# A feed-forward pair of blocks with seven sub-products: another variant of them, and other tiles that use it

### What is the reference?

```python
def swiglu(x, w_gate, w_up, w_down):
    return (jax.nn.silu(x @ w_gate) * (x @ w_up)) @ w_down

def layer_forward(x, conv_buf, lru_h, pool_buf, mem_k, mem_v, pos0, p):
    x = x + 0.5 * swiglu(rmsnorm(x, p['ffn1_norm']), p['ffn1_w_gate'], p['ffn1_w_up'], p['ffn1_w_down'])
    h = rmsnorm(x, p['mix_norm'])
    proj = h @ p['w_in']
    ...
    x = x + jnp.concatenate([y_lru, y_pool], axis=-1) @ p['w_out']
    x = x + cross_attend(rmsnorm(x, p['xattn_norm']), mem_k, mem_v, p['xattn_wq'], p['xattn_wo'])
    x = x + 0.5 * swiglu(rmsnorm(x, p['ffn2_norm']), p['ffn2_w_gate'], p['ffn2_w_up'], p['ffn2_w_down'])
    return x, conv_buf, lru_h, pool_buf
```

### Which lines change?

The seven products are those of another variant: four sums of weights and four of inputs (before: five and five), of which two are made from another sum. Four of the products (1, 6, 7, 4) are now added one after another into the same PSUM bank, and products 5 and 3 share another; ScalarE copies banks out after products 1, 5 and 6, and VectorE adds a kept copy to a bank three times per tile (before: copies after 2 and 5, and five such operations). Tiles with even and with odd numbers form two strands that may run abreast. The sums and copies lie elsewhere: those of f1 for A in the buffer `R`, and what lay there (the memory's input, keys and values) in the part of `xT` that B0 and B1 fill later; B0 and B1 are loaded once the memory's work is done, and the history is fetched into `R` at the end of that stage. The f tiles done so are now 4 to 21 in f1 for A (before: 4 to 14) and 2 to 14 in f2 for B (before: 2 to 21). In the last third of f2 for B all tiles are therefore done plainly, 16 matmuls for each block, in the order B0, S, B1, each block with its down-projection.

```diff
-SEVEN = {("f1", "A"): range(4, 15), ("f2", "B"): range(2, 22)}
+SEVEN = {("f1", "A"): range(4, 22), ("f2", "B"): range(2, 15)}
+USE = {1: 5, 2: 6, 3: 7, 4: 3}
...
-    C.memT = r(0, 2048).rearrange("p (c m) -> p c m", c=8)
...
+    half = lambda off, n: C.xT[:, 8192 + off:8192 + off + n]
+    halfb = lambda off, n: half(off, n // 2).bitcast(BF16)
+    C.memT = half(0, 2048).rearrange("p (c m) -> p c m", c=8)
+    C.mT = halfb(2048, 2048).rearrange("p (c m) -> p c m", c=8)
+    C.msq = halfb(3072, 2048).rearrange("p (c m) -> p c m", c=8)
+    C.kst = half(4096, 2048).rearrange("p (c m) -> p c m", c=8)
+    C.kT, C.vT = (halfb(1024 * i, 2048).rearrange("p (c m) -> p c m", c=8) for i in range(2))
     def quarter(t):
         return t.bitcast(BF16).rearrange("p (k t) -> p k t", k=4)
 
-    x = lambda off, n: C.xT[:, off:off + n]
...
+    flat = lambda t: t[:].bitcast(F32)
+    even = lambda t: t.rearrange("p (c t) -> p c t", c=8)
+    C.sums = {("f1", "A"): [quarter(r(1024 * i, 1024)) for i in range(4)],
+              ("f2", "B"): [quarter(r(1024 * i, 1024)) for i in range(4)]}
+    C.wsum = {("f1", "A"): [r(4096 + 256 * i, 256).bitcast(BF16) for i in range(8)],
+              ("f2", "B"): [r(4096 + 256 * i, 256).bitcast(BF16) for i in range(12)]}
+    C.stage = {("f1", "A"): [even(r(6144 + 512 * i, 512)) for i in range(3)] + [even(C.RS[:, 512 * i:512 * i + 512]) for i in range(3)] + [flat(C.qS), flat(C.oS)],
+               ("f2", "B"): [even(C.RS[:, 512 * i:512 * i + 512]) for i in range(4)] + [flat(C.qS), flat(C.oS), even(r(7168, 512))]}
+    C.fold = [halfb(o, 2048).rearrange("p (c m) -> p c m", c=8) for o in (3072, 6144)]
...
+    def weight(self, F, f, i, key):
+        C, T = self.C, self.T
+        w, u = C.slabs[T.slabs[key][0]], T.units.get((F, f, i))
+        if i in (11, 12, 21, 22):
+            o = {21: 0, 22: 512, 11: 1024, 12: 1536}[i]
+            return w[:, o:o + 512]
+        return C.wsum[F][u]
+
+    def total(self, F, i):
+        C, T = self.C, self.T
+        return C.sums[F][i - 1]
...
-    def product(self, F, t, fl, m, key, wi, slot, pair):
...
+    def product(self, F, t, fl, m, key, slot, pair):
+
+        C, f = self.C, THIRDS[t][0] + fl
+        c0, c1 = FCOL[pair[0]], FCOL[pair[1]]
+        b11, b21, b22 = C.hF[:, 0:4, c0:c0 + 512], C.hF[:, 4:8, c0:c0 + 512], C.hF[:, 4:8, c1:c1 + 512]
+        w = lambda i: self.weight(F, f, i, key)
+        if m == 1:
+            self.slab(key)
+            left, right, seen = w(11), b11, ("h", pair[2], 3)
+        elif m == 2:
+            left, right, seen = w(12), b21, ("h", pair[2], 3)
+        elif m == 3:
+            left, right, seen = w(4), b22, ("h", pair[3], 3)
+            self.pe.wait_ge(*self.ev("wsum", F, f, 4))
+            self.pe.wait_ge(*self.ev("kept", F, t, fl, 5))
+        elif m == 4:
+            left, right, seen = w(22), self.total(F, 4), ("hsum", F, 4)
+            self.pe.wait_ge(*self.ev("c22", F, t, fl))
         elif m == 5:
-            left, right = sums(1), lambda k: high(c1, k)
...
+            left, right, seen = w(1), self.total(F, 1), ("hsum", F, 1)
+            self.pe.wait_ge(*self.ev("wsum", F, f, 1))
         elif m == 6:
-            left, right = sums(2), total(1)
-            self.pe.wait_ge(*self.ev("c12", F, t, fl))
+            left, right, seen = w(2), self.total(F, 2), ("hsum", F, 2)
+            self.pe.wait_ge(*self.ev("wsum", F, f, 2))
+            self.pe.wait_ge(*self.ev("kept", F, t, fl, 1))
         else:
-            left, right = sums(3), total(2)
-            self.pe.wait_ge(*self.ev("kept", F, t, fl, 5))
+            left, right, seen = w(3), self.total(F, 3), ("hsum", F, 3)
+            self.pe.wait_ge(*self.ev("wsum", F, f, 3))
+            self.pe.wait_ge(*self.ev("kept", F, t, fl, 6))
         if f == SEVEN[F][0]:
-            self.pe.wait_ge(*self.ev(*{2: ("h", pair[2], 3), 5: ("h", pair[3], 3), 3: ("hsum", F, 3), 1: ("hsum", F, 0),
...
+            self.pe.wait_ge(*self.ev(*seen))
+        fresh = m in (1, 2, 5)
+        ps = self.room(slot) if fresh else C.psb[slot[0]]
         for k in range(4):
-            ins = self.pe.matmul(ps[:, :], left[:, 128 * k:128 * k + 128], right(k), start=(k == 0 and not more), stop=(k == 3), skip_group_check=more)
-        if more or m == 1:
+            ins = self.pe.matmul(ps[:, :], left[:, 128 * k:128 * k + 128], right[:, k, :], start=(k == 0 and fresh), stop=(k == 3), skip_group_check=not fresh)
+        if m in (2, 3, 4):
             ins.then_inc(*self.filled(slot, "m", F, t, fl, m))
         else:
             ins.then_inc(*self.up("part", "m", F, t, fl, m))
...
+    def weight_sum(self, F, f, i, key, fr):
+
+        e = self.dve
         e.wait_ge(*self.ev("slab", key))
         for k in fr:
             e.wait_ge(*self.ev(*k))
-        half = w.rearrange("p (a h c) -> p a h c", a=2, h=2)
...
+        left, right, op = {3: (11, 21, ALU.subtract), 2: (22, 3, ALU.subtract), 1: (21, 22, ALU.add), 4: (12, 2, ALU.subtract)}[i]
+        if i in (2, 4):
+            e.wait_ge(*self.ev("wsum", F, f, right))
+        e.tensor_tensor(self.weight(F, f, i, key), self.weight(F, f, left, key), self.weight(F, f, right, key), op).then_inc(*self.up("wsum", "wsum", F, f, i))
...
-        e.tensor_tensor(C.sums[F][i], left, right, op).then_inc(*self.up("hsum", "hsum", F, i))
+        if i in (2, 4):
+            e.wait_ge(*self.ev("hsum", F, {2: 3, 4: 2}[i]))
+        left, right, op = {1: (b12, b11, ALU.subtract), 3: (b22, b12, ALU.subtract), 2: (self.total(F, 3), b11, ALU.add), 4: (b21, self.total(F, 2), ALU.subtract)}[i]
+        e.tensor_tensor(self.total(F, i), left, right, op).then_inc(*self.up("hsum", "hsum", F, i))
+
+    def up_first(self, F, t, fl, slot, tile):
+        C, e = self.C, self.dve
+        e.wait_ge(*self.full(slot))
+        e.wait_ge(*self.ev("kept", F, t, fl, 1))
+        e.tensor_tensor(C.stage[F][tile], eight(C.psb[slot[0]][:, :]), C.stage[F][tile], ALU.add).then_inc(*self.taken(slot, "c11", F, t, fl))
+
+    def gate_second(self, F, t, fl, slot, tile):
+        C, e = self.C, self.dve
+        e.wait_ge(*self.ev("m", F, t, fl, 7))
+        e.wait_ge(*self.ev("kept", F, t, fl, 5))
+        e.tensor_tensor(C.stage[F][tile], eight(C.psb[slot[0]][:, :]), C.stage[F][tile], ALU.add).then_inc(*self.up("partial", "c22", F, t, fl))
...
-    def ffn_pair(F, pair, blocks, WS, stage):
+    def ffn_pair(F, pair, blocks, WS, stage, odd):
         b0, b1 = pair[0], pair[1]
         for t, (f0, nf) in enumerate(THIRDS):
             for fl in range(nf):
                 f = f0 + fl
-                if f not in SEVEN[F]:
+                if f not in SEVEN[F] or f % 2 != odd:
                     continue
                 key = (F, "gu", f)
                 rank = (5, PHASE[F], t, 0, fl, 0)
                 tiles, slots = {}, {}
                 evicted = (0, PHASE[F])
-                g = yield need(PE, ("slab", key), ("wsum", F, f), ("h", pair[2], 3), banks=("main", 1), rank=rank)
...
+                for m, bank, *keys in ((1, "a", ("h", pair[2], 3), *([("m", F, t, fl - 1, 1)] if fl and f - 1 in SEVEN[F] else ())), (2, "c"), (5, "e", ("hsum", F, 1), ("wsum", F, f, 1)), (6, "a", ("hsum", F, 2), ("wsum", F, f, 2), ("kept", F, t, fl, 1)),
+                                       (7, "a", ("hsum", F, 3), ("wsum", F, f, 3), ("kept", F, t, fl, 6)), (3, "e", ("h", pair[3], 3), ("wsum", F, f, 4), ("kept", F, t, fl, 5)),
+                                       (4, "a", ("hsum", F, 4), ("c22", F, t, fl))):
+                    g = yield need(PE, ("slab", key), *keys, banks=("main", 1) if m in (1, 5, 2) else None, rank=rank)
+                    if m in (1, 5, 2):
+                        slots[bank] = g.slots[0]
+                    E.product(F, t, fl, m, key, slots[bank], pair)
+                    for i, use in USE.items():
+                        if use == m and (F, f, i) in T.units:
+                            WS[F].give(T.units[F, f, i], ("m", F, t, fl, m))
+                    if m in (1, 5, 6):
+                        K.begin(keep(F, t, fl, m, slots[bank], stage, tiles), evicted)
+                    elif m == 2:
+                        K.begin(first_up(F, t, fl, slots, tiles), evicted)
+                    elif m == 7:
+                        K.begin(second_gate(F, t, fl, pair, slots, tiles, stage), evicted)
+                    elif m == 3:
+                        K.begin(second_up(F, t, fl, slots, tiles), evicted)
+                    else:
+                        K.begin(first_gate(F, t, fl, pair, slots, tiles, stage), evicted)
                 used[key] = used.get(key, 0) + 1
                 if used[key] == len(blocks) - 1:
                     spent(key, ("m", F, t, fl, 4))
-                yield need(PE, ("hsum", F, 1), ("c12", F, t, fl), rank=rank)
...
                 for b in (b0, b1):
-                    T.events["gu", F, t, fl, b] = T.events["m", F, t, fl, 7]
...
+                    T.events["gu", F, t, fl, b] = T.events["m", F, t, fl, 4]
```

(178 more changed lines are left out.)

22 lines of the change are left out of this document (removed).

### What did one profiled run look like?

How to read it: one execution, slowest core, us unless ns; L and a number is a source line. 1 busy time by engine, 2 the same in 40 slices (tenths; PEclk the granted TensorE clock), 3 DMA queues, 4 the chain that set the end, 5 groups by cost and what they waited for, 6 DMA issues and landing times.

```text
span 1332.9 us, 25159 instructions; the slowest of 8 cores (1326.0 to 1332.9 us)
## 1 busy us (share of the span) xinstructions
PE 1303.4 (98%) x7856; PEld 678.2 (51%) x7856; DVE 873.2 (66%) x1654; ACT 600.8 (45%) x1068; POOL 147.6 (11%) x311
## 2 busy tenths in 40 slices
PE   7999999999999999999999999999999999999995
PEld 2456655545446444555544456444554445555554
DVE  5685574467655766557677556757645688786777
ACT  3341550434864287434638725485344353031324
POOL 1111110001011100101010111111112000000000
PEclk8999999999999999999999999999999999999998
DMA  7899997527545654279697987979689854744203
GB/s 192 162 164 180 182 179 153 135 48 108 99 99 117 120 97 84 63 159 154 111 142 128 145 166 164 165 135 151 140 165 155 142 95 79 189 76 75 43 1 143
DMA packets 49326, 170.07 MB, mean 128 GB/s; under 512 B 5680, under 2 KB 9776, under 8 KB 48176
## 3 DMA queue, kind: packets, MB, share of 16 engines
q0 software_dynamic: 39600, 141.97, 62.3%
q1 hardware_dynamic: 9600, 26.50, 5.7%
HBM read 277.75 MB, written 15.87 MB: 220 GB/s over the span
## 4 chain that ended last, share of the span: by engine, by line
PE 94%; DMA 3%; DVE 1%; ACT 0%; issue 0%; SPq 0%; DVEq 0%; ACTq 0%; POOLq 0%
PE psb L353 49%; PE psb L402 23%; PE psb L447 14%; PE psb L576 4%; DMA xT<-x 2%; PE psb L374 2%; DVE xT L1062 1%; DMA R<-mem 1%; PE psb L619 1%; DMA slab<-f1gu 1%; PE psb L462 0%; PE psb L646 0%; PE psb L632 0%; DVE R L1069 0%; ACT R L722 0%
## 5 line engine op out<-in xcount | busy, mean ns | idle before, releaser
L353 PE MATMUL psb<-hF,slab 128*128 128x512 bf16 (+1 forms) x2368 | 426.8, 337 | 4.9 <-DMA slab<-f1gu 4.9
L402 PE MATMUL psb<-a,slab 128*128 128x512 bf16 (+1 forms) x1704 | 320.9, 346 | 0.0
L353 PEld LDWEIGHTS psb<-hF,slab 128*128 128x128 bf16 x2368 | 206.7, 98 | 213.4 <-issue 22.1
L402 PEld LDWEIGHTS psb<-a,slab 128*128 128x128 bf16 x1704 | 151.2, 98 | 154.5 <-issue 3.6
L1021 DVE SCALAR_TENSOR_TENSOR xT<-psb,xT 128x512 f32<-128x512 f32 (+1 forms) x232 | 138.0, 605 | 95.5 <-PE psb L402 94.0
L948 DVE TENSOR_TENSOR a<-sgt,psb 128x512 bf16<-128x512 f32 (+1 forms) x158 | 89.4, 573 | 125.2 <-PE psb L353 80.9
L681 ACT ACTIVATE sgt<-psb 128x512 f32<-128x512 f32 (+1 forms) x158 | 78.6, 506 | 173.2 <-PE psb L353 155.3
L353 PE MATMUL psb<-hM,slab 128*128 128x512 bf16 x384 | 84.8, 379 | 0.0
L681 ACT ACT_TABLE_LOAD x46 | 59.0, 1283 | 30.0 <-PE psb L353 20.5
L707 ACT ACTIVATE hM<-xT 128x512 bf16<-128x512 f32 (+1 forms) x68 | 37.5, 586 | 52.7 <-DVE xT L1021 44.8
L353 PEld LDWEIGHTS psb<-hM,slab 128*128 128x128 bf16 x384 | 37.5, 98 | 45.2
(11 more groups left out here) (254 smaller groups left out, 1662.4 us busy)
## 6 DMA issues: line engine op xcount, KB each, us to landing
slab<-f1gu POOLq DMA_DIRECT2D x44, 512.0 KB, 7.1
slab<-f2gu POOLq DMA_DIRECT2D x44, 512.0 KB, 7.4
slab<-win POOLq DMA_DIRECT2D x30, 512.0 KB, 7.8
slab<-wout POOLq DMA_DIRECT2D x20, 512.0 KB, 7.2
slab<-qk_s POOLq DMA_DIRECT2D x16, 512.0 KB, 3.5
slab<-vo_s POOLq DMA_DIRECT2D x16, 512.0 KB, 7.6
slab<-ck POOLq DMA_DIRECT2D x16, 512.0 KB, 7.1
slab<-cv POOLq DMA_DIRECT2D x16, 512.0 KB, 8.3
```

What stands on the lines that cost most here:

```text
L353: ins = self.pe.matmul(out, l, r, start=(i == 0), stop=(i == len(pairs) - 1))
L402: ins = self.pe.matmul(ps[:, 0:W], dw[:, d % 2, f, :], C.a[:, f, f0:f0 + W], start=(f == 0), stop=(f == nf - 1))
```

### How fast was the old version?

| | |
|---|---|
| time, median of 3 runs | 1334.46 us |
| time of the profiled execution | 1334.44 us |
| its span on the slowest core (core 3) | 1332.9 us |
| spans of the 8 cores | 1326.0 to 1332.9 us |
| TensorE busy | 1303.4 us, 98% |
| VectorE busy | 873.2 us, 66% |
| ScalarE busy | 600.8 us, 45% |
| GpSimd busy | 147.6 us, 11% |
| matmuls of the seven products (L447) | x868, counted over all their forms |

### Did it help?

The kernel needs nearly the same time, 0.37% more.

The changed kernel takes 1340.69 us against 1335.09 us (medians of 19 runs each); the ratio of the two is 1.0037, with a 95% interval of 1.0027 to 1.0048. It is slower by about 5 us. The medians take in some disturbed runs, which the ratio leaves out.

What follows compares the result with a forecast made beforehand. The prediction took TensorE to bound the kernel, with its work unchanged. From 1334.5 us it took 6 us off for the shorter end and added 1 us for the chained products: 1329.5 us, range 1322 to 1339.

Steps and rivals of the forecast that it cites:

- TensorE's work stays: Matmul count of the whole kernel: 31 tiles by sub-products before and after, the same seven products, so a term of 0.
- the end becomes 6 us shorter: After the last matmul: only B1's second half remains, so the span ends at 1326.8 for 1332.9 us, term -6 us.
- B0's norm queue behind B1's: End of the kernel before: B0's final norm queues behind B1's; 8 of its 512-wide gains, 5.4 us, follow the last matmul.
- the allowance of 1 us for the chained products: One-bank chain 1, 6, 7, 4, mostly first FFN: two alternating tiles cover most of each copy or addition; +1 us.
- The forecast's rival: All 31 tiles: each exposes one copy and its handoffs, about 1 us, giving 1359 us; no separate chance given.
- a lighter VectorE buys nothing: Last FFN: VectorE drops two of five PSUM additions per tile, but TensorE doesn't wait for it, so this alone gains nothing.

### Why was the prediction wrong?

The prediction was 1329.5 us, with a range of 1322 to 1339, and a faster kernel; the changed kernel took 1340.69 us, 0.37% more than before by the ratio.

**The main cause.** In the new variant four of the seven products are added one after another into one PSUM bank, with a copy by ScalarE or an addition by VectorE between them. The order of the changed kernel puts too little TensorE work between them, and TensorE stands still ahead of product 7 (mostly 0.15 us) and of product 4 (mostly 0.32 us): 9.1 us in all from 100 us on that the kernel before had not (5.3 in the first FFN, 3.8 in the last). This is more than the 6.8 us that the shorter end gives. With the same instructions, buffers and tiles, and only the order of the products moved so that more work lies between the steps of the chain, the kernel took 1328.5 us, 0.32% below the kernel before, and the gaps from 100 us on were down to 1.0 us. With the new variant but the tiles of before it was 0.4% slower, and the gaps had moved with the tiles.

**That TensorE's work stays** was right as a count: 31 tiles by sub-products before and after, and 7856 matmuls in both profiles.

**That the end becomes 6 us shorter** was right, and a little more came, 6.8 us. From the last down-projection to the end it was 16.4 us and is 9.65. With the old variant and only the last third plain it was 9.5 us, so the block order does it. The forecast had B0's norm queue behind B1's; in the trace B0's eight applications of the gains ran first, from 1316.98 to 1322.28 us, and held up B1's sixteen. After the change they are done before the last matmul. One thing was left out: with B1 alone at the end, its last multiplication of gate and up by VectorE (0.70 us) is covered by nothing, and TensorE stands still for 1.2 us ahead of the down-projection.

**The step that failed is the allowance of 1 us for the chained products**, on the ground that two tiles run alternately and cover most of each copy or addition. It measured 9.1 us. With the end (forecast -6, measured -6.8) and the handoff (put at nothing, measured 1.2) that makes +3.5 us, against some 4.9 us by the ratio. The forecast's rival, in which each of the 31 tiles exposes about 1 us, had named the mechanism; the size was in between, 4.2 us over 13 tiles or 0.32 us a tile in the last FFN, and 0.42 us a tile (8.4 us over 20) in the run with the tiles of before. The forecast took the step as the copy or the addition, 0.6 to 0.7 us, and did not ask how much other work the planned order puts beside it. The trace has more in the step. With product 7's matmuls at 1167.82 and every 0.216 us, its last starts at 1168.47; VectorE starts 0.54 us later (1169.01), takes 0.69, and product 4 starts 0.15 after its end: 1.38 us, against 0.22 + 0.86 = 1.08 of work, a gap of 0.30. For the copy it is about 0.53 + 0.59 + 0.14 = 1.26 us against 0.22 + 0.89. By these times one group of products can't cover such a step, and two (1.73 us) do. That two strands exist did not mean that they overlap at the right place: the planned order finished a tile with 7, 3, 4 and only then began the next. The rows that could have told the delay were there before the change:

```profile
1168.80 1.89 PE L447 MATMUL psb<-hF,R 128*128 128x512 bf16 x8
...
1169.97 0.59 ACT L689 COPY oS<-psb 128x512 f32<-128x512 f32 x1 [0.94 <-PE psb L447]
```

The fourth matmul of the first product here starts at 1168.80 + 3 x 0.216 = 1169.45, and ScalarE's copy 0.52 us later.

**Two gaps had one more cause.** In the last tile of the first FFN (for A) product 7 waited until 280.21 us, 1.98 us by the starts; ScalarE had loaded a table, made a norm's reciprocal root, loaded another table and run an activation ahead of the copy that the product needed:

```profile
274.49 1.28 ACT L733 ACT_TABLE_LOAD   x1
...
277.21 1.28 ACT L715 ACT_TABLE_LOAD   x1
...
279.46 0.60 ACT L708 COPY R<-psb 128x512 f32<-128x512 f32 x1
...
280.21 1.02 PE L466 MATMUL psb<-R 128*128 128x512 bf16 x4 [1.81 <-ACT R L708]
```

In the tile before it was 0.40 us, at 271.86, behind the same kind of work. That is the price of putting sub-products beside the next blocks' norms, 2.4 of the 9 us. When the products were put into another order one such gap of 0.59 us was left, so most of it too was a matter of slack.

**That a lighter VectorE buys nothing** was right for the stretch where TensorE is busy (VectorE's busy time fell by 41 us and TensorE got no faster) and is open for the end. With the tiles of before and the new variant the end was 4.0 us shorter than with the old one. But there TensorE was also done with B0's down-projection 22.1 us before its last matmul and not 14.5, which left B0's norm more time, and no run tells the two apart.

What stays open: the first 100 us, where the gaps ahead of sub-products vary from core to core by more than the 0.7 us between the two profiles, and about 1 us of what TensorE needs more behind them (11.7 us against 10.7 us counted, on a core whose clock was 1.00 in both kernels).

### What carries over to other kernels?

When products are chained in one bank through another engine, price the whole round, from the start of the last matmul to the start of the next one that depends on it (1.26 to 1.38 us here, twice the copy), and check that the laid-down order has that much independent work in each place. A saving of additions on an engine with slack is worth little if it makes the chain on the full engine longer; the order alone was worth 9 us here, more than the part of the change that was meant to gain. And read a full engine's gaps from starts, since drawn durations hide them.

### What did the runs show of the hardware that was not expected?

A TensorE that the page shows as 98% busy, with nines in nearly every slice, stood still for some 9 us in 34 gaps; the list of its waits over 1060 us to the end of the changed kernel has 0.6 us for this cause (L1003 is VectorE's addition to the bank after product 7):

```profile
PE psb L466 <- DVE RS L1003: 0.6, 3, 0.3
```

The time from the start of a group's last matmul of 512 columns to the start of the operation that reads its bank was 0.52 to 0.54 us on VectorE and ScalarE, and from the end of that operation to the next matmul 0.14 to 0.15 us. VectorE's sum of two bf16 pieces of the weights costs 0.42 us for 512 columns and 0.68 for 1024, so four sums of 512 (1.68 us) are hardly cheaper than the three operations of before (683 + 683 + 417 = 1.78 us), though they have a fifth fewer elements.
